# Split operands in the gated recurrence's input and value products, and a new panel order in the mixing stages

## The chip, the cores and the metric

The kernel runs on one core of a Trainium2 chip. The metric is the device time of one execution in microseconds (us): the median of 3 runs is 3442.76 us (3442.07 to 3443.89). The profiled execution took 3439.24 us, of which the span from its first to its last instruction is 3437.4 us.

## What is computed

Three blocks of a network run on one sequence of 512 tokens and 1024 channels. The change lies in the second block. Cut to what matters:

```python
u = _layer_norm(h) * (1.0 + sc1) + sh1
z = u @ w_in[l]
zq, zf, zi, zg, zu, zv, zga, zgb = jnp.split(z, IN_SPLITS, axis=-1)
y_a = hgrn2_mixer(zq, zf, zi, zg, lower_bounds[l], hgrn_norm_w[l]) @ w_proj_a[l]
y_b = gmlp_mixer(zu, zv, ...) @ w_proj_b[l]
gate_a = jax.nn.sigmoid(zga + b_gate[l, 0])
gate_b = jax.nn.sigmoid(zgb + b_gate[l, 1])
mix = (gate_a * y_a + gate_b * y_b) @ w_out[l]
# hgrn2_mixer, for each of 8 heads of 128 channels, in 8 chunks of 64 tokens:
#   f = lb + (1 - lb) * sigmoid(zf);  cum = cumsum(log f) in the chunk
#   state of a chunk from the one before it: exp(cum_last) * state + k^T v
#   o = (q exp(cum)) @ state + causal scores @ v
#   o * rsqrt(mean(o^2)) * norm_w * silu(zg)
```

## The kernel before

The activations lie in on-chip memory as 8 tiles of 128 channels by 512 tokens (`x`, `h`). The weights come as panels of 8 x 128 x 512 numbers (2 MB), one after another, from `wstream` into a ring of two slots (`ring`). SyncE issues the loads strictly in the order of the panels: panel n waits until the panel n - 2, which lay in the same slot, has been used for the last time (`ring.freed`).

A product of one k tile is made in one of two ways. The plain way is one float32 matmul of 128 x 128 weights with 512 columns; a trace has two MATMUL records for it. The split way writes each operand as high + low, high being the operand rounded to the type fp32r and low the rest, and makes three fp32r matmuls of it (`split_product`: high x high, high x low, low x high). For a panel to be used in this way, ScalarE copies it in four parts into `ring_high` (L136), and GpSimd subtracts these from the panel, in place (`ring_low`, L141). The parts are announced one by one, and TensorE waits for a part at the k tile where it starts.

The part of the kernel around the change, in order:

- stage `zi` (`dense_stage`): layer norm of `x` into `h`, then the values `vt` from two panels, four tiles of 128 tokens each. Plain products. The first four tiles are made with k outermost, while the norm delivers `h` tile by tile: VectorE scales (L370), centres the tile two further on (L336), and ScalarE adds the bias (L325). VectorE then scales `x` itself (`apply_raw`, L382 and L386).
- stage `hgrn`: one panel for each head, which holds the columns of query, forget, gate and of `zu` (m = 0 to 3). TensorE makes head 0's four tiles first. Then for each head n, in a loop: tiles 0 and 1 of head n + 1, the scores of head n (L1564), transposes (L1569), tile 2 of head n + 1, the state updates (L1578), tile 3 of head n + 1, the outputs of head n (L1585, L1588), and, once ScalarE has squared the outputs, the sum of squares (L1592). ScalarE takes each tile from its bank (L1629), and then squares (L1659) and takes the root (L1661); VectorE ends a head with a reciprocal, a scaling and the multiplication by the gate (L1741 to L1747), and TensorE waits for that before the next head's scores.
- stage `mixa` (`mix_stage`): four panels; panels 0 and 2 give the two halves of y, panels 1 and 3 those of the gate, all with split products. First ScalarE and VectorE split `ya` and `h` (L1909, L1934). For each pair of panels ScalarE takes the sigmoid of a gate bank (L1920) and VectorE multiplies the y bank by it (L1940). In ScalarE's order the first sigmoid stands behind `ring.high_until(act, n0 + 3)`, so behind the landing of panel 2.
- stages `zv` and `gmlp`, then `mixb`, which is `mix_stage` again with `zu` in place of `ya`, on four other panels; here VectorE multiplies and adds to `merged` (L1942, L1944).

Of the kernel before, what the change touches and what calls it, by code (L numbers as in the profile page):

```python
# [11 lines left out]
F32 = mybir.dt.float32  # L12
# [3 lines left out]
ALU = mybir.AluOpType  # L16
# [72 lines left out]
SPLIT = ("w_out_3", "w_in_3", "w_out_2", "w_out", "w_in", "w_up", "w_down", "w_mix_a", "w_zv", "w_mix_b", "w_ffn_in", "w_ffn_out")  # L89
# [88 lines left out]
def tile_of(t, i):  # L178
    return t[:, i, :]
# [1312 lines left out]
def hgrn_stage(g, h, vt, zu, ya):  # L1492
# [5 lines left out]
    with ExitStack() as own:  # L1498
# [4 lines left out]
        key, logf, cum16, cum64 = sb("key", [P, S]), sb("logf", [P, S]), sb("cum16", [P, S]), sb("cum64", [P, S])  # L1503
        e16, e64, q16, q64 = sb("e16", [P, S]), sb("e64", [P, S]), sb("q16", [P, S]), sb("q64", [P, S])
# [4 lines left out]
        sq, std, rstd = sb("sq", [P, S]), sb("std", [P, S]), sb("rstd", [P, S])  # L1509
# [26 lines left out]
        with nc.Block(no_gpsimd_drain=True) as block:  # L1536

            @block.tensor
            def _(pe):
                def gemm(n, q, m):  # L1540

                    p = n0 + q
                    if m == 0:
                        turn = (n - q) * 8
                        pe.wait_ge(ring.landed[p % SLOTS], turn + 16 * (p // SLOTS + 1))
                    pe.wait_ge(gemm_took, n * 4 + m + 1)
                    for k in range(KT):
                        mm = pe.matmul(psum[:, m, :], ring.weights(p, k, m * P, P), tile_of(h, k),  # L1548
                                       start=k == 0, stop=k == KT - 1)
                    mm.then_inc(gemm_ready, 1)  # L1550


                def body(n, q, more):
# [38 lines left out]
                    pe.matmul(psum[:, 4, :], g.ones, sq[:, :], start=True, stop=True).then_inc(sq_summed, 1)  # L1592
# [12 lines left out]
            @block.gpsimd  # L1605
            def _(pool):
                pool.memset(keys[:, 0:NSUB, :, :], 0.0).then_inc(zeroed, 1)

                pool.memset(scores[:, :, :], 0.0).then_inc(zeroed, 1)

                def body(n, q, more):
                    pool.wait_ge(head_done, n + 1)
                    pool.tensor_copy(vh[:, q, :, :], vt[:, :, bass.ds(n * P, P)]).then_inc(vh_ready, 1)

                every_head(pool, body)

            @block.scalar
            def _(act):
                act.sem_inc(gemm_took, 4)  # L1619
                act.wait_ge(lb_ready, 1)  # L1620
# [26 lines left out]
                def body(n, q, more):  # L1647
# [5 lines left out]
                    if more:  # L1653
# [3 lines left out]
                        take(n + 1, (q + 1) % 2, 3)  # L1657
                    act.wait_ge(o_ready, n + 1)
                    act.activation(sq[:, :], psum[:, 5, :], ACT.Square).then_inc(squared, 1)  # L1659
                    act.wait_ge(sq_summed, n + 1)  # L1660
                    act.activation(std[:, :], psum[:, 4, :], ACT.Sqrt, scale=1.0 / P, bias=g.eps[EPS_RMS]).then_inc(std_ready, 1)  # L1661
# [7 lines left out]
                every_head(act, body)  # L1669

            @block.vector
            def _(dve):
# [46 lines left out]
                def body(n, q, more):  # L1719
# [21 lines left out]
                    dve.reciprocal(rstd[:, :], std[:, :]).then_inc(rstd_ready, 1)  # L1741
                    dve.wait_ge(rstd_ready, n + 1)
                    out = head_of(ya, n)
                    dve.scalar_tensor_tensor(out, psum[:, 5, :], col("hgrn_norm"), rstd[:, :], ALU.mult, ALU.mult)\
# [126 lines left out]
def mix_stage(g, name, panels_at, to_split, y, u, out, bias, add):  # L1871
# [4 lines left out]
    with ExitStack() as own:  # L1876
# [5 lines left out]
        with nc.Block(no_gpsimd_drain=True) as block:  # L1882

            @block.tensor
            def _(pe):
                for p in range(4):
                    for m in range(4):
                        if p >= 2:
                            pe.wait_ge(done, 4 * (p // 2 - 1) + m + 1)
                        for k in range(KT):  # L1890
                            if m == 0:
                                ring.wait_part(pe, n0 + p, k)
                                if p < len(to_split):
                                    pe.wait_ge(low_ready, DT * p + k + 1)
# [3 lines left out]
                    ring.freed[n0 + p] = (tile_ready, 4 * (p + 1))  # L1898
# [7 lines left out]
            def _(act):  # L1906
# [5 lines left out]
                for t in range(DT):  # L1912
# [4 lines left out]
                    act.wait_ge(tile_ready, 8 * (t // 4) + 4 + t % 4 + 1)  # L1917
# [12 lines left out]
            def _(dve):  # L1930
# [5 lines left out]
                for t in range(DT):  # L1936
                    dve.wait_ge(gate_ready, t + 1)
                    gt, y_bank = gate[:, t % 4, :], psum[:, t % 4, :]
# [8 lines left out]
def block_2(g, x, h):  # L1947
    nc, ring, psum, col = g.nc, g.ring, g.psum, g.col
    with ExitStack() as own:
# [4 lines left out]
        with ExitStack() as two:  # L1954
            zu, zu_low = with_low(nc, two, "zu", [P, DT, S])
# [4 lines left out]
            def token_tiles(name, to, func, halves):  # L1960
                return [Tile([FIRST[name] + c], 0, PANEL, h, None, "act",
                             (lambda out: lambda a, bank: a.activation(out, bank, func))(to[:, t, c * PANEL:(c + 1) * PANEL]),
                             tokens=t, halves=halves) for c in range(2) for t in range(TT)]

            with nc.sbuf_tensor("vt", [P, TT, D], F32) as vt:
                dense_stage(g, "zi", token_tiles("w_zi", vt, ACT.Copy, None), FIRST["w_head"] + SLOTS,
                            norm=lambda sem, scratch: Norm(g, sem, "n4", x, h, scratch, EPS_LN, lambda t: m(1, t), lambda t: m(0, t),
                                                           before=lambda t: col("norm_final", t)))
                hgrn_stage(g, h, vt, zu, ya)
            merged, merged_low = with_low(nc, two, "merged", [P, DT, S])  # L1970
            with ExitStack() as own2:
                high = g.open_split(two, "mix")
                y_high, y_high_at = placed(nc, own2, "y_high", [P, DT, S], F32R)
                halves = (high, g.h_low)
                y = (y_high, ya_low)
                mix_stage(g, "mixa", "w_mix_a", [(ya, y), (h, halves)], y, halves, merged, lambda t: col("b_gate", t), False)
# [5 lines left out]
                dense_stage(g, "zv", token_tiles("w_zv", gv, ACT.Gelu, halves), FIRST["w_mix_b"] + SLOTS,  # L1982
# [1230 lines left out]
```

## Time and profile before

| | value |
|---|---|
| median of 3 runs | 3442.76 us |
| profiled execution | 3439.24 us, span 3437.4 us |
| TensorE busy (matmul) | 3173.1 us, 92% |
| VectorE busy | 1839.9 us, 54% |
| ScalarE busy | 1571.7 us, 46% |
| GpSimd busy | 654.9 us, 19% |
| mean granted TensorE clock | 0.953 |
| stage zi | products from 822.4 to 879.0 us |
| stage hgrn | 880.2 to 1183.1 us |
| stage mixa | 1183.4 to 1282.3 us |
| stage mixb | 1353.7 to 1445.3 us |

TensorE is busy nearly throughout, and its busy time is that of records that overlap, so a stretch is better read by the times at which products start.

### The profile page before, as it was taken

How to read it: one execution, taken by the hardware profiler on the slowest of the kernel's cores; microseconds unless marked ns; L12 is line 12 of the kernel's file. 1: busy time of each engine (PE TensorE's matmuls, PEld its weight loads, DVE VectorE, ACT ScalarE, POOL GpSimd, SP SyncE). 2: the span in 40 equal slices, each digit the busy share in tenths (PEclk: the TensorE clock that was granted, in tenths of full speed). 3: DMA queues.
4: the chain of work that ended last, by engine and by line, in shares of the span. 5: the costliest groups of instructions: out<-in, count | busy, mean ns of one | idle time of the engine just before them, and what ended most of it. 6: DMA issues, size and time to landing. Idle time of an engine off the chain costs nothing. (4 is left out here: it accounts for less than half of the span.)

```text
span 3437.4 us, 38083 instructions
## 1 busy us (share of the span) xinstructions
PE 3173.1 (92%) x13528; PEld 2336.1 (68%) x13528; DVE 1839.9 (54%) x2192; ACT 1571.7 (46%) x2115; POOL 654.9 (19%) x345
## 2 busy tenths in 40 slices
PE   7987899998999798979999884999999999999997
PEld 6755678785455486758888664777777777777753
DVE  3256433425245513261032545878878888888764
ACT  4334444422445422332232323666666666666652
POOL 3400234441000143424444330000000000000010
PEclk9987999999999798999999995999999999999998
DMA  3243322222111121212222614999999999999971
GB/s 143 98 171 123 121 75 98 98 93 79 71 52 49 49 97 62 98 49 98 98 98 98 272 49 198 379 404 404 403 402 400 408 401 403 407 400 404 405 270 49
DMA packets 65732, 694.17 MB, mean 202 GB/s; under 512 B 6928, under 2 KB 7312, under 8 KB 25584
## 3 DMA queue, kind: packets, MB, share of 16 engines
q1 hardware_dynamic: 54480, 650.57, 48.1%
q0 software_dynamic: 7056, 25.69, 1.9%
q10 hardware_dynamic: 4112, 16.78, 1.2%
q8 instruction: 53, 0.87, 0.1%
q14 instruction: 31, 0.25, 0.0%
HBM read 654.74 MB, written 38.27 MB: 202 GB/s over the span
## 5 line engine op out<-in xcount | busy, mean ns | idle before, releaser
L141 POOL TENSOR_TENSOR ring_low<-ring,mix_ring_high 128x1024 fp32r<-128x1024 f32 x116 | 287.5, 2514 | 455.3 <-ACT mix_ring_high L136 455.3
L202 PE MATMUL psum<-ex_high,ex_rows_high 128*128 128x512 f32 x768 | 317.7, 414 | 6.8 <-DVE ring_low L2626 6.8
L204 PE MATMUL psum<-ex_high,ex_rows_low 128*128 128x512 f32 x768 | 305.3, 398 | 0.0
L141 POOL TENSOR_TENSOR ring_low<-ring,ff_ring_high 128x1024 fp32r<-128x1024 f32 x72 | 175.0, 2463 | 415.6 <-ACT ff_ring_high L136 227.1
L202 PE MATMUL psum<-mix_high,mix_ring_high 128*128 128x512 f32 x608 | 238.1, 392 | 12.6 <-DVE h_low L345 8.6
L204 PE MATMUL psum<-mix_high,ring_low 128*128 128x512 f32 x608 | 237.6, 391 | 0.0
L136 ACT ACTIVATE mix_ring_high<-ring 128x1024 fp32r<-128x1024 f32 x116 | 113.2, 1047 | 269.7 <-DMA ring<-wstream 269.7
L2626 DVE TENSOR_TENSOR ring_low<-ring,ex_high 128x2048 fp32r<-128x2048 f32 x96 | 214.3, 2287 | 40.2 <-ACT ex_high L2568 40.2
L2626 DVE TENSOR_TENSOR ex_more_low<-ex_more,ex_high_in_x 128x2048 fp32r<-128x2048 f32 x96 | 219.5, 2287 | 22.1 <-ACT ex_high_in_x L2568 22.1
L1548 PE MATMUL psum<-h,ring 128*128 128x512 f32 x512 | 224.0, 594 | 1.1 <-ACTq L1619 1.1
L2524 PE MATMUL psum<-ex_more,ex_act_t 128*128 128x512 f32 x512 | 224.9, 592 | 0.0
L2568 ACT ACTIVATE ex_high_in_x<-ex_more 128x1024 fp32r<-128x1024 f32 x192 | 200.5, 1063 | 40.1 <-PE psum L204 39.7
L2626 DVE TENSOR_TENSOR ex_more_low<-ex_more,ex_high 128x2048 fp32r<-128x2048 f32 x96 | 216.7, 2285 | 0.0
L2457 POOL CAST ex_index<-table 128x1 uint32 x32 | 5.9, 185 | 1081.7 <-PE psum L2475 1081.7
L202 PE MATMUL psum<-ff_high,ff_ring_high 128*128 128x512 f32 x480 | 189.6, 395 | 18.4 <-DVE mid_low L719 7.7
L203 PE MATMUL psum<-ring_low,ex_rows_high 128*128 128x512 f32 x512 | 200.3, 391 | 0.0
L203 PE MATMUL psum<-ex_more_low,ex_rows_high 128*128 128x512 f32 x512 | 199.6, 390 | 0.0
L2568 ACT ACTIVATE ex_high<-ex_more 128x1024 fp32r<-128x1024 f32 x192 | 192.9, 1056 | 6.4 <-PE psum L204 6.4
L204 PE MATMUL psum<-ff_high,ring_low 128*128 128x512 f32 x480 | 188.9, 394 | 0.0
L203 PE MATMUL psum<-h_low,mix_ring_high 128*128 128x512 f32 x480 | 187.2, 390 | 0.0
L2568 ACT ACTIVATE ex_high<-ring 128x1024 fp32r<-128x1024 f32 x192 | 185.1, 1054 | 0.3 <-ACT ex_sig L2557 0.3
L1548 PEld LDWEIGHTS psum<-h,ring 128*128 128x128 f32 x512 | 96.1, 190 | 118.1 <-issue 117.2
(554 smaller groups left out, 6933.8 us busy)
## 6 DMA issues: line engine op xcount, KB each, us to landing
ex_more<-moe_w SPq DMA_DIRECT2D x128, 2048.0 KB, 9.6
ring<-wstream SPq DMA_DIRECT2D x87, 2048.0 KB, 8.1
ring<-moe_w SPq DMA_DIRECT2D x64, 2048.0 KB, 11.0
ex_bias_up<-moe_b SPq DMA_DIRECT2D x32, 1024.0 KB, 11.2
y_rows<-ex_y SPq DMA_DIRECT2D x33, 512.0 KB, 11.0
y_rows<-mx_zero ACTq DMA_DIRECT2D x1, 16384.0 KB, 49.9
x<-xt SPq DMA_DIRECT2D x8, 256.0 KB, 5.8
rel<-rel_bias SPq DMA_DIRECT2D x1, 2048.0 KB, 10.5
```

What stands on the lines that cost most here:

```text
L136: act.activation(high, full, ACT.Copy).then_inc(self.high_ready, 1)
L141: e.tensor_tensor(low, full, high.bitcast(F32), ALU.subtract).then_inc(self.low_ready, 1)
L202: pe.matmul(out, a[0], b[0], start=start, stop=False)
L203: pe.matmul(out, a[0], b[1], start=False, stop=False)
L204: return pe.matmul(out, a[1], b[0], start=False, stop=stop)
L1548: mm = pe.matmul(psum[:, m, :], ring.weights(p, k, m * P, P), tile_of(h, k), start=k == 0, stop=k == KT - 1)
L2457: pool.tensor_copy(index[:, :], r.table[:, bass.ds(b, 1)]).then_inc(index_ready, 1)
L2524: mm = pe.matmul(psum[:, s + 2, :], act_t[:, k - 4, :], weights(s, k), start=False, stop=k == KT - 1)
L2568: act.activation(slots(n, 1), piece(s)[:, part_of(c)], ACT.Copy).then_inc(high_ready, 1)
L2626: dve.tensor_tensor(low_piece(s)[:, at], piece(s)[:, at], slots(n, 2).bitcast(F32), ALU.subtract)\
```

## The change

In `zi` and `hgrn` the plain products become split ones. The norm of `zi` now delivers `h` as high and low; VectorE also subtracts the four parts of the first value panel, GpSimd those of the next two. In `hgrn` each head's body gets, on ScalarE, four copies of the panel of the head after next, between taking tile 3 and squaring, and on GpSimd the four subtractions, behind its copy of the head's values. The last two bodies do so for `mixa`'s first two panels. So `mixa` no longer splits `h`. To make room, several tiles of the recurrence share memory (`cum16`, `e16`, `q16`; `logf`, `cum64`), `vt` is stored by heads in the place of `ya`, and the three rows `sq`, `std`, `rstd` lie in `sums`.

In `mix_stage`, for both mixing stages, TensorE takes the panels in the order 1, 0, 2, 3, and `ring.freed` follows: the slot of panel 0 is free after both.

```diff
-SPLIT = ("w_out_3", "w_in_3", "w_out_2", ...
+SPLIT = ("w_zi", "w_head", "w_out_3", "w_in_3", "w_out_2", ...
@@ hgrn_stage
-        key, logf, cum16, cum64 = ...
+        key, cum64, e64, q64 = sb("key", [P, S]), sb("cum64", [P, S]), sb("e64", [P, S]), sb("q64", [P, S])
+        q16 = sb("q16", [P, S])
+        cum16 = e16 = q16
+        logf = cum64
...
                     for k in range(KT):
-                        mm = pe.matmul(psum[:, m, :], ring.weights(p, k, m * P, P), tile_of(h, k),
-                                       start=k == 0, stop=k == KT - 1)
+                        if m == 0 and k % (KT // PARTS) == 0:
+                            pe.wait_ge(ring.low_ready, (n - q) * PARTS + PARTS * SPLIT_INDEX[p] + k // (KT // PARTS) + 1)
+                        mm = split_product(pe, psum[:, m, :], ring.halves(p, k, m * P, P), tile_halves(high, g.h_low, k),
+                                           k == 0, k == KT - 1)
...
@@ GpSimd
+                ring.low_until(pool, n0 + SLOTS)
                 def body(n, q, more):
                     pool.wait_ge(head_done, n + 1)
...
+                    for c in range(PARTS):
+                        p = n0 + SLOTS + q
+                        full, high_part, low = list(ring.split_parts(p))[c]
+                        pool.wait_ge(ring.high_ready, (n - q) * PARTS + PARTS * SPLIT_INDEX[p] + c + 1)
+                        pool.tensor_tensor(low, full, high_part.bitcast(F32), ALU.subtract).then_inc(ring.low_ready, 1)
@@ ScalarE
                 act.sem_inc(gemm_took, 4)
+                ring.high_until(act, n0 + SLOTS)
...
                         take(n + 1, (q + 1) % 2, 3)
+                    p = n0 + SLOTS + q
+                    act.wait_ge(gemm_ready, n * 4 + 4)
+                    act.wait_ge(ring.landed[p % SLOTS], (n - q) * 8 + 16 * (p // SLOTS + 1))
+                    for full, high_part, _ in ring.split_parts(p):
+                        act.activation(high_part, full, ACT.Copy).then_inc(ring.high_ready, 1)
                     act.wait_ge(o_ready, n + 1)
@@ mix_stage
-                for p in range(4):
+                for p in (1, 0, 2, 3):
...
-                                if p < len(to_split):
-                                    pe.wait_ge(low_ready, DT * p + k + 1)
+                                if p == 0:
+                                    pe.wait_ge(low_ready, k + 1)
...
-                    ring.freed[n0 + p] = (tile_ready, 4 * (p + 1))
+                    ring.freed[n0 + p] = (tile_ready, 4 * ((1, 0, 2, 3)[p] + 1))
@@ block_2
-                dense_stage(g, "zi", token_tiles("w_zi", vt, ACT.Copy, None), FIRST["w_head"] + SLOTS, norm=...)
-                hgrn_stage(g, h, vt, zu, ya)
+            dense_stage(g, "zi", token_tiles("w_zi", vt, ACT.Copy, True), FIRST["w_head"] + SLOTS,
+                        norm=... high=high, low=g.h_low), dve_lows=True, split_to=FIRST["w_head"] + 1)
+            hgrn_stage(g, high, vt, zu, ya)
...
-                mix_stage(g, "mixa", "w_mix_a", [(ya, y), (h, halves)], y, halves, merged, lambda t: col("b_gate", t), False)
+                mix_stage(g, "mixa", "w_mix_a", [(ya, y)], y, halves, merged, lambda t: col("b_gate", t), False)
```

## Rows read from the trace of the kernel before

**Rows 1.** Busy time by stretch: each engine's busy us and instructions, granted clock, DMA
```profile
822.00:879.00 57.00, 56.57 (x128) 24.84 (x128) 16.86 (x22) 10.04 (x16) 0.00 (x0) 0.97 0.10 37
908.00:1155.00 247.00, 242.65 (x1188) 126.78 (x1186) 116.59 (x199) 123.48 (x161) 5.65 (x6) 1.00 0.17 62
1183.00:1239.00 56.00, 47.03 (x193) 38.17 (x194) 26.40 (x20) 23.18 (x33) 31.12 (x12) 0.87 0.11 38
1239.00:1283.00 44.00, 43.46 (x192) 35.67 (x190) 2.66 (x4) 10.82 (x13) 18.92 (x8) 1.00 0.26 96
```

**Rows 2.** Timeline of one head: start, duration, instruction, [idle before it, releaser]
```profile
1014.31 13.90 PE L1548 MATMUL psum<-h,ring 128*128 128x512 f32 x32
...
1045.90 1.28 ACT L1629 ACT_TABLE_LOAD   x1 [1.75 <-PE psum L1548]
1047.20 0.60 ACT L1629 ACTIVATE zu<-psum 128x512 f32 x1
1048.23 0.60 ACT L1659 ACTIVATE hg_sq<-psum 128x512 f32<-128x512 f32 x1 [0.43 <-PE psum L1588]
1048.88 1.12 PE L1592 MATMUL psum<-hg_sq,const 128*128 128x512 f32 x2 [0.69 <-ACT hg_sq L1659]
...
1049.84 0.59 PE L1548 MATMUL psum<-h,ring 128*128 128x512 f32 x1
```

**Rows 3.** Timeline of stage zi's start, VectorE and TensorE
```profile
820.78 0.75 DVE L370 SCALAR_TENSOR_TENSOR h<-h,mod,zi_scratch 128x512 f32<-128x512 f32 x1
...
822.43 38.16 PE L473 MATMUL psum<-ring,h 128*128 128x512 f32 x85 [7.00 <-ACT h L325]
```

**Rows 4.** All instructions of L141 and L345 on VectorE: ns min/median/max, first and last start
```profile
L141 DVE TENSOR_TENSOR ring_low<-ring,in_ring_high x4: 1215/1218/1225, 19.1 to 29.6; 128x1024 fp32r<-128x1024 f32 x4
...
L345 DVE SCALAR_TENSOR_TENSOR h_low<-h,mod,mix_high x8: 743/745/752, 1531.6 to 1542.8; 128x512 fp32r<-128x512 f32 x8
```

**Rows 5.** Timeline of ScalarE at the end of the recurrence and start of mixa
```profile
1154.81 0.60 ACT L1659 ACTIVATE hg_sq<-psum 128x512 f32<-128x512 f32 x1 [1.80 <-PE psum L1588]
...
1183.42 4.27 ACT L1909 ACTIVATE y_high<-ya 128x512 fp32r<-128x512 f32 x8 [5.26 <-PEq L1536]
```

**Rows 6.** Timeline of TensorE: first products of mixa, of its panel 1, and of mixb
```profile
1191.26 0.80 PE L202 MATMUL psum<-y_high,mix_ring_high 128*128 128x512 f32 x1 [13.83 <-POOL ring_low L141]
...
1217.02 0.39 PE L202 MATMUL psum<-mix_high,mix_ring_high 128*128 128x512 f32 x1
...
1355.18 0.77 PE L202 MATMUL psum<-zu_high,mix_ring_high 128*128 128x512 f32 x1 [13.73 <-DVE zu_low L1934]
```

**Rows 7.** Timeline of mixa's panel 2 on ScalarE, GpSimd and VectorE; mixb's addition last
```profile
1225.39 3.90 ACT L136 ACTIVATE mix_ring_high<-ring 128x1024 fp32r<-128x1024 f32 x4 [25.96 <-DMA ring<-wstream]
...
1226.54 9.49 POOL L141 TENSOR_TENSOR ring_low<-ring,mix_ring_high 128x1024 fp32r<-128x1024 f32 x4 [16.19 <-ACT mix_ring_high L136]
...
1230.61 1.27 ACT L1920 ACTIVATE mixa_gate<-psum,cols 128x512 f32<-128x512 f32 x2
...
1231.33 1.28 DVE L1940 TENSOR_TENSOR merged<-mixa_gate,psum 128x512 f32<-128x512 f32 x2 [19.84 <-ACT mixa_gate L1920]
...
1394.79 2.16 DVE L1944 TENSOR_TENSOR merged<-merged,mixb_gate 128x512 f32<-128x512 f32 x1
```

**Rows 8.** Groups of VectorE instructions from 1183 to 1235 us: busy us, mean ns
```profile
L1934 DVE TENSOR_TENSOR h_low<-h,mix_high 128x512 fp32r<-128x512 f32 x8 | 19.5, 2500 | 3.0 <-ACT mix_high L1909 3.0
L1934 DVE TENSOR_TENSOR ya_low<-ya,y_high 128x512 fp32r<-128x512 f32 x8 | 4.9, 684 | 1.0 <-ACT y_high L1909 1.0
```

**Rows 9.** Timeline of TensorE: two restarts after a short idle stretch
```profile
1284.30 0.47 PE L202 MATMUL psum<-mix_ring_high,mix_high 128*128 128x512 f32 x1 [1.84 <-PEq L1882]
...
1330.67 3.58 PE L1830 MATMUL psum<-gmlp_ws_on_chip,const 128*128 128x512 f32 x4 [2.60 <-POOL gmlp_ws_on_chip L1812]
```

**Rows 10.** Busy time by stretch: granted clock (third value from the end) after idle stretches
```profile
1330.70:1333.80 3.10, 3.10 (x4) 1.47 (x5) 1.79 (x4) 2.65 (x4) 0.00 (x0) 0.50 0.93 396
...
1191.30:1197.30 6.00, 6.00 (x14) 4.57 (x15) 5.27 (x3) 6.00 (x11) 6.00 (x3) 0.50 0.00 0
```

More of the change, by code:

```diff
@@ L1488, in block_1, with hgrn_stage @@
                      lambda sem, buf, final: Sums(g, sem, x, buf, final, True, lambda t: col("norm_final", t)))
-def hgrn_stage(g, h, vt, zu, ya):
+def hgrn_stage(g, high, vt, zu, ya):
     nc, ring, psum, cols, col = g.nc, g.ring, g.psum, g.cols, g.col
@@ L1508, in hgrn_stage @@
         key_t, state, scores = sb("key_t", [P, TT, P]), sb("state", [P, NCH, P]), sb("scores", [P, TT, P])
-        sq, std, rstd = sb("sq", [P, S]), sb("std", [P, S]), sb("rstd", [P, S])
+        sq, std, rstd = (g.sums[:, i, :] for i in range(3))
         gemm_ready, gemm_took, lb_ready, zeroed = sem("gemm_ready"), sem("gemm_took"), sem("lb_ready"), sem("zeroed")
@@ L1916, in _ @@
                             ring.high_until(act, n0 + 3)
-                    act.wait_ge(tile_ready, 8 * (t // 4) + 4 + t % 4 + 1)
+                    act.wait_ge(tile_ready, t + 1 if t < 4 else 8 + t + 1)
                     if t >= 4:
@@ L1954, in block_2 @@
         with ExitStack() as two:
+            high = g.open_split(two, "mix")
+            halves = (high, g.h_low)
             zu, zu_low = with_low(nc, two, "zu", [P, DT, S])
@@ L1958, in block_2 @@
             ya_low = nc.alloc_sbuf_tensor_at("ya_low", [P, DT, S], F32R, offset=ya_at)
[L1960 to L1968, printed above, removed]
-                hgrn_stage(g, h, vt, zu, ya)
+            vt = nc.alloc_sbuf_tensor_at("vt", [P, HH, TT, P], F32, offset=ya_at)
@@ new lines, in token_tiles, with take @@
+            def token_tiles(name, to, func, by_head):
+                def take(c, t):
+                    if by_head:
+                        return lambda a, bank: a.activation(to[:, 4 * c:4 * c + 4, t, :], bank.rearrange("p (n v) -> p n v", v=P), func)
+                    return lambda a, bank: a.activation(to[:, t, c * PANEL:(c + 1) * PANEL], bank, func)
+                return [Tile([FIRST[name] + c], 0, PANEL, h, None, "act", take(c, t), tokens=t, halves=halves)
+                        for c in range(2) for t in range(TT)]
@@ L1970, in block_2 @@
+            dense_stage(g, "zi", token_tiles("w_zi", vt, ACT.Copy, True), FIRST["w_head"] + SLOTS,
+                        norm=lambda sem, scratch: Norm(g, sem, "n4", x, h, scratch, EPS_LN, lambda t: m(1, t), lambda t: m(0, t),
+                                                       before=lambda t: col("norm_final", t), high=high, low=g.h_low),
+                        dve_lows=True, split_to=FIRST["w_head"] + 1)
+            hgrn_stage(g, high, vt, zu, ya)
             merged, merged_low = with_low(nc, two, "merged", [P, DT, S])
```

27 lines of the change are left out of this document (12 added, 15 removed).

## The prediction

> **What bounds the kernel now.** I read the busy time by stretch first, for the stages that the change touches. In the recurrence TensorE is busy for 242.65 of 247 us at clock 1.00, with VectorE and ScalarE near half of it and GpSimd nearly idle [rows 1]: matmuls set the end there. Then the timeline of one head, to see in which order its waits end [rows 2], and those of the two stages beside it. In mixa's first half TensorE is busy for only 47.03 of 56 us at clock 0.87; its second half is full, 43.46 of 44 us [rows 1].
>
> **The prices.** A plain product of one k tile: 32 records, so 16 products, take 13.90 us, 0.87 us each [rows 2]. A split one: 192 records, 64 products, take 43.46 us, 0.68 us [rows 1]. Each turned product saves 0.19 us; there are 64 in zi and 256 in the recurrence, together 60 us if nothing else changed. The Trainium skill (FP8 and Floating Point Precision, TensorE Precision Notes) says that a true float32 product makes four passes, so three would save a quarter: 0.22 us each, 69 us in all. The rows give 22% instead, and the sum goes by them. A panel's split costs ScalarE 3.90 us in four copies; GpSimd starts 1.15 us after the first copy and needs 9.49 us, 2.37 us a part [rows 7].
>
> **Stage zi.** Before, the first product starts at 822.43, 1.65 us after VectorE's first scaling at 820.78 [rows 3], and the last ends at 879.0 [rows 1]. After, VectorE first subtracts a quarter panel (1.22 us, [rows 4]), then makes two rounds of scaling and centring (1.32 us each, 0.66 us an instruction as they follow one another, from the 0.75 us of [rows 3]) and the first low tile (0.7 us, [rows 4]): TensorE starts at about 825.3. From there VectorE delivers a tile every 2.0 or 3.2 us, 2.6 in the mean, and TensorE needs four products, 2.7 us: TensorE sets the end. 64 products take 43.5 us and restart at the half clock (below) costs 2.2: end at 871.0, a gain of **8.0 us**. GpSimd's parts of the second panel begin as the norm ends (about 841) and are done before the four first tiles are (849 to 850), even at 2.7 us a part; the first head's panel is freed there, lands about 8 us on, and its last part is ready near 870. So they are hidden, narrowly.
>
> **The recurrence.** Head 0's four tiles run alone: 32 x 0.19 = **6.0 us** gained. ScalarE is held up here until the second head's panel has landed, but its work on head 0 still ends before the scores need it, 10.9 us after the four tiles.
>
> Of a head of 35.53 us (1014.31 to 1049.84, [rows 2]) 6.0 us go. But four copies now stand between ScalarE's taking of tile 3 and its squaring, and the sum of squares, and behind it the next head's products, wait for the squares. ScalarE has 0.43 us to spare there [rows 2], so 3.9 - 0.4 = 3.5 us come back, and TensorE's idle stretch of 0.69 us grows to 4.2 us. Next, the next-but-one head's panel: copies start 2.0 us after tile 3 is done, GpSimd's parts are ready 5.4, 7.8, 10.2 and 12.5 us after it, and TensorE wants them from 7.5 us on, 1.36 us apart: the last one holds it by 0.95 us. Last, the clock. After 2.60 us of idle TensorE ran at 0.50 (1.2 GHz) for the next 3.1 us; after 1.84 us it did not [rows 9, 10]. So I expect the half clock after most of the 4.2 us stretches. It doubles the sum of squares (0.96 us more) and, partly hidden behind the wait for the parts, 0.4 us of products. A head then takes 35.5 - 6.0 + 3.5 + 0.95 = 34.0 us at full clock, 35.3 at half; I take 34.8, nearer the half clock. Heads 1 to 5 of the loop gain 5 x 0.7 = **3.5 us**; the first body, whose panel was split before the loop, **2.0**; in the seventh, the products alone, 6.0 less 1.1 for the parts: **4.9**. Its squaring stands in the chain that ends the stage (squares, root, reciprocal, gate, then the last head's scores); ScalarE had 1.80 us to spare [rows 5], so 3.9 - 1.8 = 2.1 us, and up to 1.4 more where VectorE's gating meets GpSimd: **2.8 lost**. The last body's copies fit into ScalarE's wait for the outputs. The stage gains 6.0 + 2.0 + 3.5 + 4.9 - 2.8 = **13.6 us** (8 to 20 by the bounds of the head).
>
> VectorE slows down beside GpSimd's subtractions: a low tile took 2500 ns there and 684 ns alone [rows 8]. In a head this falls on the gating and one product of q, which end some 5 us before they are wanted, so I price it at nothing. The Trainium skill (GPSIMD Engine Reference, Specifications) says that GpSimd's interfaces to SBUF are shared with VectorE, with contention for instructions with two SBUF inputs; by that rule the trace agrees, and it speaks against the change: it is what the slower rival rests on.
>
> **The start of the mixing stages.** mixa opened at 1183.42 [rows 5], but TensorE started at 1191.26, behind ScalarE's splits and GpSimd's first part [rows 6]. With the gate's panel first, whose operands are ready, it starts at about 1183.5, and `ya` is split meanwhile. Both halves of the stage's first pair then end 43.5 us later, plus 3.0 for six microseconds at the half clock [rows 10]: 1230.0 against 1238.8 (panel 1 started at 1217.02, [rows 6], and takes 21.75). Gain **8.8 us**. In mixb the wait before 1355.18 [rows 6] is nearly all for the stage before; only a first high and low tile, 1.5 us, go. Gain **1.5 us**.
>
> **What the new order costs.** SyncE loads in order, and panel 2 needs panel 0's slot. Before, that was free after the first panel, and loading and splitting lay under the second. Now it is free after both: nothing covers them. From the free slot to ScalarE's first copy pass 8.4 us (1217.02 to 1225.39, [rows 6, 7]). ScalarE copies, loads a table, takes the first sigmoid (done 5.9 us after the first copy), and VectorE multiplies 0.7 us: the bank that TensorE must wait for is free at 8.3 + 5.9 + 0.7 = 14.8 us. The last low part is ready at 8.3 + 1.15 + 9.49 = 18.9 us, just before TensorE needs it. Restarting costs 1.5 to 3 us at half clock, 2.2 in the mean (six microseconds at most, [rows 10]). So mixa loses 14.8 + 2.2 = **17.0 us**. In mixb the bank is free only after VectorE's addition, 2.16 us beside GpSimd [rows 7]: **19.2 us**. What is late next, panel 3, lands one transfer behind panel 2 and has 21.75 us of cover.
>
> **The sum.** - 8.0 - 13.6 - 8.8 - 1.5 + 17.0 + 19.2 = + 4.3 us. The profiled execution would go from 3439.24 to 3443.5; the median of the runs lies 3.5 us above it, so the time is 3442.76 + 4.3 = 3447.1 us. 0.2% (6.9 us) is about what a measurement can tell from no change, so "same" reaches from 3435.9 to 3449.6.
>
> **The rivals.** (a) *The splits find room in a head*: the squares are not delayed. For it speaks ScalarE's half-idle time [rows 1], against it the order of its instructions. Heads would take 29.5 us; the stage gains 48 instead of 13.6: 3412.7 us. (b) *The load of panel 2 doesn't hold TensorE*, so that the reordering only gains: 4.3 - 36.2, 3410.9 us. Against it stands the order of the queue; this is also the case in which the change does what it says. (c) *Slower by contention*: in each head VectorE's two-input work and GpSimd's subtractions overlap, so a part takes 2.7 us instead of 2.37 (1.3 us a head), the gating chain 1.4 us more [rows 8], and the half clock lies over all of it. A head of 37.5 us, six times 2.7 us more: 3463 us. It decides as soon as a head takes over 35.5 us, for then the recurrence's loop loses.
>
> **How the numbers follow.** Forecast 0.74, (a) 0.09, (b) 0.03, (c) 0.14. The forecast's own spread is about 7 us either way (the head's bounds, five times 0.7; two restarts at 1.5 to 3; zi's start): of its 0.74 some 0.44 lie within 0.2%, 0.27 above, 0.03 below. Faster: 0.09 + 0.03 + 0.03 = 0.15; same 0.44; slower 0.27 + 0.14 = 0.41. The range leaves out (a) and (b), and takes in (c)'s middle: 3434 to 3463.
>
> **What would show it.** zi's products end 8 us earlier; the sum of squares starts about 4.2 us after the last output product, with the clock at 0.5 behind it; spacing of heads near 34.8 us; TensorE starts mixa at once, and between its second and third panel is idle for 14.8 us (17 in mixb), with ScalarE waiting for the landing. I'd be wrong if heads came every 30 us or if that idle stretch were missing.

## The result and the profile after

| | before | after |
|---|---|---|
| median of 12 runs, us | 3444.13 (3436.32 to 3446.94) | 3450.59 (3447.85 to 3454.45) |
| ratio to before, 95% interval | | 1.0022 (1.0015 to 1.0030) |
| span of the profiled execution, us | 3437.4 | 3448.7 |
| mean granted TensorE clock | 0.953 | 0.946 |
| the changed block, us | 722.3 | 728.9 |

The changed kernel takes 6.5 us more, which lies on the 0.2% that a measurement can tell, and the interval leaves "no change" out narrowly. The engines' busy times on the page of the kernel after:

```profile
PE 3134.7 (91%) x13848; PEld 2405.1 (70%) x13848; DVE 1843.9 (53%) x2196; ACT 1605.0 (47%) x2147; POOL 735.3 (21%) x381
```

TensorE is busy for 38.4 us less than before and the kernel is not faster: the matmuls did become cheaper, and idle stretches took what they gave. GpSimd has 80 us more, ScalarE 33 us more.

The two profiled spans differ by 11.3 us, but 3.4 us of that lie ahead of anything that changed. The timeline of TensorE has the averages of zi's norm at this time in the kernel after, and at 810.19 us in the kernel before; over the other runs of this case the same product starts anywhere from 806.5 to 815.3 us.

```profile
813.60 2.04 PE L292 MATMUL psum<-sums,const 128*128 128x512 f32 x2 [4.33 <-PEq L601]
```

So all times below are taken from that product on, up to the first product of the second feed-forward (the "block" of the tables): 722.3 us before, 728.9 after. The timeline gives a mark at each of the prediction's steps:

| mark, us behind the norm's averages | before | after | difference | forecast |
|---|---|---|---|---|
| zi's last product ends | 68.8 | 60.6 | -8.2 | -8.0 |
| mixa opens (ScalarE's first split of `ya`) | 373.2 | 352.9 | -20.4 | -21.6 |
| mixa's first pair of panels ends | 428.6 | 398.4 | -30.2 | -30.4 |
| mixa's last product ends | 472.3 | 459.1 | -13.2 | -13.4 |
| mixb's first product starts | 545.0 | 531.3 | -13.7 | -14.9 |
| mixb's last product ends | 635.1 | 640.5 | +5.4 | +4.3 |
| the feed-forward's first product starts | 722.3 | 728.9 | +6.6 | +4.3 |

**One head of the recurrence**, timeline of the kernel after (start, duration, instruction, idle time before it and its releaser); before it was [rows 2]:

```profile
993.63 1.28 ACT L1638 ACT_TABLE_LOAD   x1 [0.34 <-PE psum L204]
994.92 0.60 ACT L1638 ACTIVATE zu<-psum 128x512 f32 x1
995.41 3.88 ACT L1671 ACTIVATE mix_ring_high<-ring 128x1024 fp32r<-128x1024 f32 x4
...
996.54 6.98 POOL L1620 TENSOR_TENSOR ring_low<-ring,mix_ring_high 128x1024 fp32r<-128x1024 f32 x3 [24.90 <-ACT mix_ring_high L1671]
999.20 0.59 ACT L1673 ACTIVATE sums<-psum 128x512 f32<-128x512 f32 x1
999.84 2.07 PE L1593 MATMUL psum<-sums,const 128*128 128x512 f32 x2 [3.93 <-ACT sums L1673]
...
1006.96 0.69 DVE L1762 TENSOR_TENSOR ya<-ya,hg_gate 128x512 f32 x1
```

ScalarE takes tile 3, copies four parts, and only then squares. TensorE, which waited 0.69 us for the squares before, waits 3.93, and its sum of squares then takes 2.07 us where it took 1.12. The clock says why, in the busy time by stretch of the kernel after (each engine's busy us and instructions, granted clock, DMA). The first line is the recurrence's loop, the second the 3 us behind the wait, at 0.52, the lower of the two levels (1.2 GHz); the loop of before was at 1.00 throughout [rows 1]:

```profile
908.00:1120.00 212.00, 188.44 (x1253) 152.43 (x1252) 101.39 (x168) 126.44 (x157) 59.30 (x30) 0.94 0.16 60
999.90:1003.00 3.10, 3.10 (x6) 1.83 (x7) 0.33 (x1) 1.88 (x2) 3.10 (x2) 0.52 0.10 42
```

From sum of squares to sum of squares a head took 35.53 us before; now 35.67, 34.81, 34.62, 35.98, 34.78 and 34.51, in the mean 35.06. The head's 32 products became 6.0 us cheaper by the prediction's price, and 0.5 us of it arrived. TensorE does not wait for GpSimd's parts here: the last one is done 6.0 us behind the start of the sum of squares, and the product that needs it starts 6.5 to 7.9 us behind it, because the half clock has made TensorE late. How long the half clock lasts also makes the difference between the heads of 35.7 to 36.0 us and those near 34.8.

**mixa**, timeline of the kernel after. TensorE starts at once [before: rows 6], but between its first and second pair of panels stands this [before: rows 7]:

```profile
1166.48 0.76 PE L202 MATMUL psum<-mix_high,mix_ring_high 128*128 128x512 f32 x1 [6.40 <-PEq L1538]
...
1212.02 0.81 SPq L114 DMA_DIRECT2D ring<-wstream  x2
...
1219.88 3.90 ACT L136 ACTIVATE mix_ring_high<-ring 128x1024 fp32r<-128x1024 f32 x4 [49.15 <-DMA ring<-wstream]
...
1225.09 2.42 ACT L1935 ACTIVATE mixa_gate<-psum,cols 128x512 f32<-128x512 f32 x4
...
1225.80 2.48 DVE L1957 TENSOR_TENSOR merged<-mixa_gate,psum 128x512 f32<-128x512 f32 x4 [53.78 <-ACT mixa_gate L1935]
...
1226.55 0.80 PE L202 MATMUL psum<-y_high,mix_ring_high 128*128 128x512 f32 x1 [14.56 <-DVE merged L1957]
```

Read it from the bottom. TensorE was idle for 14.56 us and waited for VectorE's product, that for the sigmoid, the sigmoid stands behind four copies, the copies waited for a landing, and the load was issued at 1212.02, when TensorE had just finished its first pair. Busy time by stretch shows the same from afar: two full stretches of 46 us, and between them 15 us without a product.

```profile
1166.00:1212.00 46.00, 45.51 (x192) 37.20 (x192) 4.91 (x8) 4.28 (x8) 0.00 (x0) 0.96 0.00 1
...
1227.00:1273.00 46.00, 45.68 (x192) 37.25 (x191) 3.26 (x6) 10.32 (x13) 22.25 (x10) 0.95 0.13 46
```

In the first stretch the transfers stand at 0.00: both slots are held, and the queue can load nothing.

**mixb** the same, with VectorE's addition between [rows 7]:

```profile
1399.61 3.90 ACT L136 ACTIVATE mix_ring_high<-ring 128x1024 fp32r<-128x1024 f32 x4 [50.50 <-DMA ring<-wstream]
...
1406.26 2.00 DVE L1961 TENSOR_TENSOR merged<-merged,mixb_gate 128x512 f32<-128x512 f32 x1
...
1408.31 0.80 PE L202 MATMUL psum<-zu_high,mix_ring_high 128*128 128x512 f32 x1 [16.76 <-DVE merged L1961]
```

### The profile page after: what moved, and what is told of

Read it like the earlier page. It is cut to its first block and busy times, and to the rows that moved or that the text cites. A ratio compares the mean times of both kernels' runs of the same rounds, so it can differ in the third digit from the quotient of the medians.

```text
span 3448.7 us, 38856 instructions
## 1 busy us (share of the span) xinstructions
PE 3134.7 (91%) x13848; PEld 2405.1 (70%) x13848; DVE 1843.9 (53%) x2196; ACT 1605.0 (47%) x2147; POOL 735.3 (21%) x381
## 5 line engine op out<-in xcount | busy, mean ns | idle before, releaser
L141 POOL TENSOR_TENSOR ring_low<-ring,mix_ring_high 128x1024 fp32r<-128x1024 f32 x120 | 295.3, 2493 | 518.2 <-ACT mix_ring_high L136 518.2
L202 PE MATMUL psum<-mix_high,mix_ring_high 128*128 128x512 f32 x864 | 350.1, 405 | 31.9 <-PEq L1815 11.2
L204 PE MATMUL psum<-mix_high,ring_low 128*128 128x512 f32 x864 | 341.6, 395 | 0.0
L203 PE MATMUL psum<-h_low,mix_ring_high 128*128 128x512 f32 x736 | 291.6, 396 | 0.0
L136 ACT ACTIVATE mix_ring_high<-ring 128x1024 fp32r<-128x1024 f32 x124 | 121.0, 1048 | 334.0 <-DMA ring<-wstream 334.0
L141 POOL TENSOR_TENSOR ring_low<-ring,ff_ring_high 128x1024 fp32r<-128x1024 f32 x72 | 174.8, 2463 | 419.6 <-ACT ff_ring_high L136 227.5
L202 PEld LDWEIGHTS psum<-mix_high,mix_ring_high 128*128 128x128 f32 x864 | 166.5, 193 | 72.8 <-issue 30.8
L204 PEld LDWEIGHTS psum<-mix_high,ring_low 128*128 128x128 f32 x864 | 165.9, 192 | 35.5
```

The costliest lines, as they stand in the source:

```text
L136: act.activation(high, full, ACT.Copy).then_inc(self.high_ready, 1)
L141: e.tensor_tensor(low, full, high.bitcast(F32), ALU.subtract).then_inc(self.low_ready, 1)
L202: pe.matmul(out, a[0], b[0], start=start, stop=False)
L203: pe.matmul(out, a[0], b[1], start=False, stop=False)
L204: return pe.matmul(out, a[1], b[0], start=False, stop=stop)
```

## Experiments

Two questions were to be told apart: whether the new panel order's stall is what cancels the split products, and what in a head eats them (the squares' place in ScalarE's order, the clock, or contention between VectorE and GpSimd). "Block" is the stretch defined above, in the profiled execution; ratios are to the kernel before, run beside each. Diffs are against the kernel after where nothing else is said.

| kernel | ratio to before (95%) | block, us | against after |
|---|---|---|---|
| after | 1.0022 (1.0015 to 1.0030) | 728.9 | |
| old_order | 0.9905 (0.9890 to 0.9920) | 693.7 | -35.2 |
| gates_in_stream | 0.9901 (0.9886 to 0.9916) | 690.3 | -38.6 |
| early_copies | 0.9936 (0.9921 to 0.9951) | 700.6 | -28.3 |
| both | 0.9807 (0.9793 to 0.9820) | 659.7 | -69.2 |
| both_late_last | 0.9821 (0.9807 to 0.9835) | 656.1 | -72.8 |
| warm | 1.0020 (1.0010 to 1.0030) | 728.8 | -0.1 |
| warm_loop | 1.0011 (1.0002 to 1.0020) | 725.6 | -3.3 |
| gates_before | 0.9996 (0.9986 to 1.0005) | 722.2 | -6.7 |
| mixb_alone (the kernel before with the new order in mixb) | 1.0056 (1.0042 to 1.0071) | 741.6 | +12.7 |

**The order of the panels undone** (old_order): the split products of zi and the recurrence stay.

```diff
-                for p in (1, 0, 2, 3):
+                for p in range(4):
...
-                    ring.freed[n0 + p] = (tile_ready, 4 * ((1, 0, 2, 3)[p] + 1))
+                    ring.freed[n0 + p] = (tile_ready, 4 * (p + 1))
...
-                    act.wait_ge(tile_ready, t + 1 if t < 4 else 8 + t + 1)
+                    act.wait_ge(tile_ready, 8 * (t // 4) + 4 + t % 4 + 1)
```

> The changed kernel with one part undone: both mixing stages take their panels in the order 0, 1, 2, 3 again, and each slot is free after its own panel. My theory (the new order uncovers the load and the split of panel 2): the idle stretches of 14.6 and 16.8 us between the second and third panel vanish, with 2.2 us each of half clock; about 1.5 us come back at each stage's start, where the y panel must wait for the first low tile. The block gets 33 us shorter than in the changed kernel, so 26 us below the kernel before, near 3417 us. Rival (the third panel would wait for VectorE's last products or another engine anyway): less than 15 us.

The block fell by 35.2 us, the ratio to 0.9905. Without its stall the rest of the change is worth 1% of the kernel. In mixa, busy time by stretch and the timeline of old_order:

```profile
1164.00:1255.00 91.00, 89.90 (x384) 73.90 (x384) 9.09 (x15) 21.33 (x28) 28.43 (x12) 0.97 0.20 70
```

```profile
1198.04 9.48 POOL L141 TENSOR_TENSOR ring_low<-ring,mix_ring_high 128x1024 fp32r<-128x1024 f32 x4 [38.56 <-ACT mix_ring_high L136]
...
1202.12 1.27 ACT L1935 ACTIVATE mixa_gate<-psum,cols 128x512 f32<-128x512 f32 x2
```

The stage's matmuls run in 91 us with TensorE busy for 89.90 of them; panel 2 is split under panel 1. And the start is nearly as early as with the new order:

```profile
1162.89 4.27 ACT L1924 ACTIVATE y_high<-ya 128x512 fp32r<-128x512 f32 x8 [5.65 <-PEq L1538]
...
1164.39 0.76 PE L202 MATMUL psum<-y_high,mix_ring_high 128*128 128x512 f32 x1 [7.87 <-DVE ya_low L1949]
```

TensorE begins 1.50 us behind ScalarE's first split of `ya`, where it took 7.84 us before (1183.42 to 1191.26, [rows 5, 6]). So 6.3 us of the gain at mixa's start come from the last heads' bodies, which have split its panel by then, and the order itself is worth 1.5 there; the first pair of panels ends at 400.3 us behind the norm's averages, 1.9 later than in the kernel after.

**The order kept, and the gate's panels put first in the stream** (gates_in_stream): TensorE starts with the gate's panel as in the change, but it is now panel 0, and its slot is free after the first panel.

```diff
-                for p in (1, 0, 2, 3):
+                for p in range(4):
...
-                                if p == 0:
+                                if p == 1:
...
-                            mm = split_product(pe, psum[:, 4 * (p % 2) + m, :], ring.halves(n0 + p, k, m * P, P),
-                                               tile_halves(*(u if p % 2 else y), k), k == 0, k == KT - 1)
+                            mm = split_product(pe, psum[:, 4 * (1 - p % 2) + m, :], ring.halves(n0 + p, k, m * P, P),
+                                               tile_halves(*(y if p % 2 else u), k), k == 0, k == KT - 1)
...
-        "w_mix_a": by_turns(panels(i["w_proj_a_2"][0], al(D)), panels(w2, al(6 * D, 7 * D))),
+        "w_mix_a": by_turns(panels(w2, al(6 * D, 7 * D)), panels(i["w_proj_a_2"][0], al(D))),
```

(`w_mix_b` likewise, and the waits for `tile_ready` by the new numbers: `t + 5` and `t + 9`.)

> The changed kernel, with the gate's panel put first in the stream of weights as well, so that TensorE, the ring and SyncE all take gate, y, gate, y in the order of loading, and each slot is free after its own panel. My theory: the early start of the stage stays and the two idle stretches go, 36 us less than the changed kernel, near 3414 us, 2 to 3 us below the run with the old order. Rival (the gate-first order is itself what holds the third panel, by the banks that VectorE must free): no better than the changed kernel.

The block fell by 38.6 us, 3.4 more than with the old order; the two medians don't tell them apart (3413.36 and 3413.45 us). In the two traces this kernel is ahead by 1.2 us at mixa's first product, by 2.8 at zv's first and by 3.2 at mixb's first and last, so mixb's own start gives about 0.4 of it, where 1.5 was expected. Busy time by stretch in mixa, a full stage again, and the timeline of its first product:

```profile
1167.00:1257.00 90.00, 89.00 (x384) 73.22 (x384) 10.19 (x16) 22.01 (x29) 28.42 (x12) 0.98 0.20 71
```

```profile
1167.24 0.77 PE L202 MATMUL psum<-mix_high,mix_ring_high 128*128 128x512 f32 x1 [6.40 <-PEq L1538]
```

**The copies moved to where ScalarE is idle** (early_copies): to the start of a head's body, ahead of tile 0 of the next head, so that the squares no longer stand behind them.

```diff
                 def body(n, q, more):
+                    p = n0 + SLOTS + q
+                    act.wait_ge(gemm_ready, n * 4 + 4)
+                    act.wait_ge(ring.landed[p % SLOTS], (n - q) * 8 + 16 * (p // SLOTS + 1))
+                    for full, high_part, _ in ring.split_parts(p):
+                        act.activation(high_part, full, ACT.Copy).then_inc(ring.high_ready, 1)
                     if more:
...
-                    p = n0 + SLOTS + q
-                    act.wait_ge(gemm_ready, n * 4 + 4)
-                    act.wait_ge(ring.landed[p % SLOTS], (n - q) * 8 + 16 * (p // SLOTS + 1))
-                    for full, high_part, _ in ring.split_parts(p):
-                        act.activation(high_part, full, ACT.Copy).then_inc(ring.high_ready, 1)
                     act.wait_ge(o_ready, n + 1)
```

> The changed kernel, with ScalarE's four copies of a head's panel moved from between tile 3 and the squares to the start of the body, where ScalarE sits idle for 5.1 us until the head before is done. My theory (the copies stand in front of the squares, and these hold TensorE 3.5 us, its low parts 0.95 us and the half clock about 1 us a head): heads come every 29.6 us instead of 35.2, clock 1.00 throughout, 34 us less in all, near 3416 us. Rival (GpSimd's subtractions beside VectorE's chain, or ScalarE's chain, set a head's length): heads of 32 us or more, under 20 us gained.

The block fell by 28.3 us, six short of what was expected. Heads came every 29.93 us (the first 31.57) in place of 35.06, with the clock at 1.00, as busy time by stretch of early_copies shows:

```profile
940.00:1090.00 150.00, 146.57 (x1013) 120.58 (x1011) 111.08 (x140) 108.44 (x132) 53.04 (x25) 1.00 0.19 70
```

In its timeline the squares follow the outputs after 0.43 us, as before the change, and the copies fill a wait. VectorE's gating, though, now lies beside GpSimd's subtractions and takes 2.77 us; in the kernel after, where GpSimd had nothing left to do at that point, it took 0.69:

```profile
987.81 0.60 ACT L1673 ACTIVATE sums<-psum 128x512 f32<-128x512 f32 x1 [0.43 <-PE psum L1589]
...
993.39 3.90 ACT L1661 ACTIVATE mix_ring_high<-ring 128x1024 fp32r<-128x1024 f32 x4 [2.99 <-DMA ring<-wstream]
...
994.73 2.77 DVE L1762 TENSOR_TENSOR ya<-ya,hg_gate 128x512 f32 x1
...
1117.14 1.04 PE L1565 MATMUL psum<-hg_q,hg_keys 128*64 128x16 f32 x16 [7.83 <-DVE ya L1762]
```

In the loop TensorE has other products meanwhile. The last line is the one place where it has none: the last head's scores wait for the seventh head's gating, 7.83 us, where the kernel after waited 5.68. From the seventh head's sum of squares to the last one's it is 21.96 us, 2.7 more than in the kernel after: nearly half of the missing six. The first head's 31.57 us are another 1.6 of it.

**Both edits together** (both).

> Both edits: gate panels first in the stream and ScalarE's copies at the start of the body. The stages don't overlap, so if both theories hold the gains add up: 70 us less than the changed kernel, near 3380 us, 1.9% below the kernel before. If one of them falls, only the other's 34 to 36 us.

The block fell by 69.2 us, the sum of 38.6 and 28.3 and 2.3 more: they don't interfere. The ratio is 0.9807, so this kernel beats the one before and the one after. Busy time by stretch over six heads, TensorE at 98% and full clock:

```profile
930.00:1107.00 177.00, 173.27 (x1206) 142.94 (x1204) 133.13 (x168) 127.45 (x156) 66.58 (x30) 1.00 0.18 64
```

**The last body's copies back at their old place** (both_late_last), to price the contention at the seventh head.

```diff
                 def body(n, q, more):
                     if more:
+                        copies(n, q)
                         take(n + 1, (q + 1) % 2, 0)
...
+                    if not more:
+                        copies(n, q)
                     act.wait_ge(o_ready, n + 1)
```

> The run with both edits, but in the last head the copies stand where the changed kernel had them, behind key_t. In the run with early copies the last but one head's multiplication by its gate took 2.74 us instead of 0.69, beside GpSimd's first subtraction of the last panel, and the last scores wait for it. My theory (contention with GpSimd): 0.69 us again, the stage 2.0 us shorter, with the same heads of 29.93 us. Rival (it ran slow for another reason): no difference.

Timelines at the last head, of both and then of both_late_last:

```profile
1113.55 2.84 DVE L1762 TENSOR_TENSOR ya<-ya,hg_gate 128x512 f32<-128x512 f32 x1
...
1116.44 1.79 PE L1565 MATMUL psum<-hg_q,hg_keys 128*64 128x16 f32 x30 [7.92 <-DVE ya L1762]
```

```profile
1114.20 0.69 DVE L1767 TENSOR_TENSOR ya<-ya,hg_gate 128x512 f32<-128x512 f32 x1
...
1114.94 1.25 PE L1565 MATMUL psum<-hg_q,hg_keys 128*64 128x16 f32 x20 [5.77 <-DVE ya L1767]
```

The gating takes 0.69 us instead of 2.84, TensorE waits 2.15 us less, and the block is 3.6 us shorter. The other 1.5 us lie in the last head's outputs: the granted clock is back at 1.00 from 16 us behind the seventh sum of squares on, while in both it stays at 0.50 to the head's end. The ratios (0.9821 and 0.9807) don't show it: it is a reading of two traces.

**The clock alone** (warm): four products of constants, whose results are overwritten, fill TensorE's wait ahead of the sum of squares. They are meant to change only how busy the engine is.

```diff
                     mm.then_inc(o_ready, 1)
+                    for _ in range(4):
+                        pe.matmul(psum[:, 4, :], g.ones, g.starts16, start=True, stop=True)
                     pe.wait_ge(squared, n + 1)
```

> The changed kernel with four plain matmuls of constants added for each head, behind its output products, in a bank whose old content nobody needs: they fill the 3.93 us in which TensorE waits for the squares (3.5 us at full clock) and change nothing else. My theory (the half clock after that wait costs each head about 1 us, because it doubles the sum of squares and the first products): the clock stays at 1.00 through the recurrence, a head takes 34.0 us instead of 35.2, 7 us less in all. Rival (the half clock costs nothing, since the low parts are late anyway): heads of 35 us or more, no gain.

The block did not move (-0.1 us). Busy time by stretch and the timeline of one head of warm:

```profile
908.00:1120.00 212.00, 205.35 (x1295) 156.37 (x1294) 106.52 (x180) 129.14 (x162) 59.58 (x30) 1.00 0.16 60
```

```profile
986.83 3.65 PE L1593 MATMUL psum<-const 128*128 128x512 f32 x8
...
990.92 0.70 PE L1595 MATMUL psum<-sums,const 128*128 128x512 f32 x1 [0.44 <-ACT sums L1675]
...
997.05 0.50 PE L202 MATMUL psum<-mix_high,mix_ring_high 128*128 128x512 f32 x1 [0.67 <-POOL ring_low L1622]
```

The clock did stay at 1.00, and a head took 34.33 us instead of 35.06: the half clock cost 0.73 us a head, 4.4 us over six. The last head lost as much again (23.67 us instead of 19.23): there the added products began at the half clock, took 4.4 us (not the 7 that the next expectation names), and the sum of squares queued behind them. The last line shows what the clock had hidden: at full speed TensorE comes early to the last low part and waits 0.67 us for it.

**The same in the loop only** (warm_loop).

```diff
+                    for _ in range(4 if more else 0):
```

> The run with added matmuls of constants, but with none in the last head. In that run the heads took 34.3 us instead of 35.1, yet the last one 23.7 instead of 19.2: there the squares aren't held up by copies, the clock is at half, and the four added matmuls take 7 us ahead of the sum of squares. My theory: heads of 34.3 us stay, the last one takes 19.2 again, so the block ends 4.4 us earlier than in the changed kernel. Rival (something else in the added work lengthened the stage): the last head still over 22 us.

Heads of 34.4 us again (the mean of the first five; the sixth took 34.08), the last one 20.13 where 19.2 was expected, the block 3.3 us shorter. The added products had thus cost 3.5 us of warm's 4.4 at the last head; the other 0.9 stay without them, since the clock is still at 0.50 when the last outputs run, 17 to 19 us behind the seventh sum of squares, where it was back at 1.00 in the kernel after.

So of the 5.1 us a head between the kernel after and early_copies (35.06 and 29.93), 0.7 is clock. The other 4.4 went only when the copies were moved: 3.2 of it is the squares' delay (TensorE's waits of 3.93 and 0.69 us), and the 1.2 left over are the last low part. In warm_loop it is done 6.08 us behind the sum of squares' start and its product starts at 6.14; in early_copies, where the parts are ready long before, the same product starts at 5.07. At full clock the part is late; in the kernel after the half clock covers this wait.

**The second split behind the sigmoids** (gates_before): ScalarE takes the four sigmoids first, and only then waits for panel 2.

```diff
-                        if t == 0:
-                            ring.high_until(act, n0 + 3)
...
                     if t == 3:
+                        ring.high_until(act, n0 + 3)
                         ring.high_until(act, n0 + 4)
```

> The changed kernel with ScalarE's wait for panel 2 put behind the first four sigmoids of each mixing stage instead of in front, so that VectorE frees the y banks early. My theory (landing and split of panel 2 alone are long enough to hold TensorE): the idle stretches shrink only to the first low part, 8.3 + 1.15 + 2.37 = 11.8 us, and the first tile of the third panel still ends with the last part, at 20.2 us or a little later, so only 1.5 to 2 us gained in mixa and 3.5 to 4 in mixb, 5 to 6 us in all. Rival (ScalarE's order is the cause, not the load): TensorE goes on at once, 30 us gained.

In the timeline of gates_before the same stall ends with another releaser, and TensorE now waits for the first low part:

```profile
1221.23 3.90 ACT L136 ACTIVATE mix_ring_high<-ring 128x1024 fp32r<-128x1024 f32 x4 [29.05 <-DMA ring<-wstream]
...
1224.86 0.77 PE L202 MATMUL psum<-y_high,mix_ring_high 128*128 128x512 f32 x1 [11.65 <-POOL ring_low L141]
```

11.65 and 11.72 us of idle time in place of 14.56 and 16.76, together 8.0 less, of which 6.7 came through. It shows how the stall is made up: some 12 us are transfer and first split, the rest is ScalarE's and VectorE's order behind it.

**The order by itself** (mixb_alone): the kernel before, with the new order in mixb only, where there is almost nothing to win by it.

```diff
+        order = (1, 0, 2, 3) if add else (0, 1, 2, 3)
...
-                for p in range(4):
+                for p in order:
```

> The kernel before with one part of the change alone: panel order 1, 0, 2, 3 in stage mixb only. My theory: 1 us gained at the stage's start and 18.9 us lost between the second and third panel, so 18 us more than the kernel before, 0.5%. Rival (the loss in the changed kernel comes from its other edits, as the tiles' new places): the same time as before, or 1 us less.

The block grew by 19.3 us against the kernel before, the ratio is 1.0056. mixb's first product starts 0.8 us earlier and its last one ends 17.9 us later, so the stall costs 18.7 us where 18.9 was expected; the other 1.4 us come behind mixb, where nothing was changed. The stall stands in the timeline as it does in the kernel after, without a split product in zi or the recurrence:

```profile
1411.55 3.90 ACT L136 ACTIVATE mix_ring_high<-ring 128x1024 fp32r<-128x1024 f32 x4 [49.20 <-DMA ring<-wstream]
...
1420.25 0.79 PE L202 MATMUL psum<-zu_high,mix_ring_high 128*128 128x512 f32 x1 [16.77 <-DVE merged L1947]
```

## Why the prediction was right, and where it was off

The prediction gave 3447.1 us and a range of 3434 to 3463; the median came out at 3450.59, and the difference to before at +6.5 us where +4.3 was forecast. The steps below miss by +1.4, -1.0, +1.0 and +1.2 us and by less elsewhere, so part of the closeness is that two of them cancel; none is large beside the two stalls. Step by step:

- **Price of a split product, and zi**: 8.2 us gained, 8.0 forecast. Right.
- **The recurrence**: 12.2 us gained, 13.6 forecast. The mechanism was the forecast one in its main part: the copies in front of the squares, a wait of 3.93 us where 4.2 was expected, the half clock behind it. What was off is the size of a head, 35.06 us for 34.8, nearer the end of the range at which the half clock follows each wait. It did. The miss lies in the loop's heads 1 to 5, which gained 1.8 us where 3.5 was forecast; head 0 and the first body gained 8.1 for 8.0. The runs give the same parts in other sizes: 3.2 for the delay (3.5 forecast), 0.7 for the clock (1.3), 1.2 for the last low part (0.95). The wait for that part, though, which the prediction counts in every head, shows only at full clock, in warm and warm_loop; in the kernel after the half clock stands in its place.
- **mixa's start**: the mark moves by 9.8 us, from -20.4 to -30.2, where 8.8 was forecast. The pair took 45.5 us, so that the half clock cost 2.0 us and not 3.0. The prediction booked the whole gain to the new order; by old_order, whose first pair ends 1.9 us later, the rest belongs to the parts split in the recurrence.
- **The stall in mixa**: 17.0 us lost, 17.0 forecast; idle 14.56 us, 14.8 forecast. **In mixb**: 19.1 lost, 19.2 forecast; idle 16.76 us, 17 forecast. mixb_alone shows the second by itself at 18.7, and old_order, without both, is 35.2 us shorter. Right, and shown.
- **mixb's start**: here a term was missing. Between zv's products and mixb's first one 2.1 us were gained (0.8 in mixb_alone, where only the order of mixb differs; the rest was not traced), but zv, ahead of it, began at the half clock in the kernel after and lost 1.6, so that 0.5 us came through instead of 1.5. Busy time by stretch of the kernel after at zv's start and at that of the product of `merged` with `w_out`, the first behind mixb:

```profile
1276.00:1279.20 3.20, 3.20 (x9) 2.49 (x8) 0.00 (x0) 0.00 (x0) 0.00 (x0) 0.50 0.99 417
...
1458.10:1463.00 4.90, 4.90 (x12) 3.88 (x13) 4.90 (x9) 3.74 (x7) 0.00 (x0) 0.50 0.54 231
```

- **Behind mixb** nothing was priced, since nothing there changed, and 1.2 us were lost: 1.0 in the product of `merged` with `w_out`, where the half clock lasted longer (the kernel before: 0.57 over 1449.4 to 1453.3), the rest in the norm ahead of the feed-forward. Together with the 1.6 us at zv this is more than the whole miss of the block, 2.3 us. The sum treated the clock as belonging to the change's own waits; it also moved at restarts behind them. For zv the runs tie this to the stall in mixa (see below). Behind mixb they don't: from mixb's last product to the feed-forward's first pass 87.2 us in the one trace of the kernel before and 87.7 to 88.6 in all ten others, in old_order without a stall 88.2. Whether the change costs anything there stays open.
- **Rival (a)**, that the splits find room in a head, did not happen, but early_copies shows that the room was there: 29.93 us a head, 29.5 by the rival's sum. The rival erred in the order of ScalarE's instructions, not in its time. **Rival (b)**, that panel 2's load holds nobody, fell: 3413 us, near its 3410.9, came only once the order of use matched that of loading again, in old_order and gates_in_stream.
- **Rival (c)**, slower by contention: heads took 35.06, not over 35.5 us, so its point of decision was not reached. The contention exists. The Trainium skill (GPSIMD Engine Reference, Specifications) says that VectorE and GpSimd share their interfaces to SBUF, and the traces agree: the gating takes 0.69 us alone and up to 2.84 beside a subtraction. But in the kernel after, GpSimd is done before the gating comes; where the two do meet, in both, it costs TensorE a wait at a single head, 2.15 us.

What stays open: whether the first block's spread of some 9 us from run to run (806.5 to 815.3) has one cause. And the stretches of the block, both_late_last's 3.6 us among them, are each read from a single trace.

## What to carry to other kernels

In a ring of slots with loads in a fixed order, the order of use and the order of loading are one decision: using the second panel first holds both slots for the length of two panels, and the next transfer and its preparation (15 to 17 us here) lie bare. Put the panel that is wanted first at the front of the stream instead, and the early start costs nothing that the runs here show. And when work is added to an engine that is half idle, look at what stands behind it in that engine's order: the same four copies cost 5.1 us a head more in front of the squares than at a place where the engine waited anyway; there a head of 29.93 us is 0.4 above the 29.5 that cheaper products alone would give.

## What was unexpected of the hardware

- The length of an idle stretch alone didn't decide on the clock. TensorE was idle for 1.84 us ahead of zv in the kernel before, and no half clock followed [rows 9]; it was idle for 1.85 us at the same place in the kernel after, and the next 3.2 us were at 0.50, as shown above. The prediction took the first as a rule. What differed was what came before: in the five traces that have mixa's stall, some 48 us ahead of this place (after, early_copies, warm, warm_loop, gates_before), an idle stretch of 1.84 to 1.85 us was followed by 0.50 for about 3 us; in the three that don't (before, old_order, mixb_alone), 1.84 us were followed by 1.00. The slower start costs zv 1.6 us each time (48.0 us to the first product of gmlp, and 46.4). In the timeline of the kernel after:

```profile
1274.53 0.47 PE L202 MATMUL psum<-mix_ring_high,mix_high 128*128 128x512 f32 x1 [1.85 <-PEq L1897]
...
1458.02 0.80 PE L202 MATMUL psum<-mix_high,mix_ring_high 128*128 128x512 f32 x1 [3.94 <-DVE merged_low L414]
```

- The half clock was cheap here: 0.73 us a head, though it halves the speed of some 3 us of work, because TensorE would otherwise have waited for GpSimd's last part. From the sum of squares to the scores a head takes 1.9 us longer in the kernel after than in early_copies, but 1.2 of these stay in warm_loop, at full clock.
- Filling the wait with products that nobody needs kept the clock at 1.00 in the loop, where it had brought 4.4 us over six heads. At the last head the engine was at the half clock already, and the same four products cost 3.5 us there.
